# Attention of the second layer: 192 keys per 64 queries, values stationary, heads outermost, and half of its output projection inside the attention

## The chip, the cores and the metric

One NeuronCore of a Trainium2 chip runs one program. The metric is the device time of one execution in microseconds, lower is better; before the change it is 2493.94 us, the median of 3 runs (2492.28 to 2496.45).

## What is computed

The reference is one inference step of a two-layer encoder on 1024 new frames of one stream and 64 frames of a running stream, 1088 rows of 1024 features. Layer 0 mixes differential attention and causal pooling, layer 1 is sliding-window attention with 16 query heads on 2 key/value heads of 64 and a sink per head; each layer ends in a gated ConvFFN. What matters here is layer 1:

```python
def swa_prompt(q, k, v, sink):          # chunks of 64 queries, each sees 3 chunks of keys: 192
    ...
    kb, vb = band(k), band(v)
    ...
    mask = (key_pos >= 0)[:, None, None, None, :]
    out = sink_attend(qc, kb, vb, sink, mask)
def sink_attend(q, k, v, sink, mask):   # softmax over the keys and one sink logit
    ...
    p = jax.nn.softmax(jnp.concatenate([s, sk], axis=-1), axis=-1)[..., :-1]
    return jnp.einsum('...kgqj,...jkd->...qkgd', p.astype(v.dtype), v)
# odd_mixer: return o @ w_out (1024 x 1024), added to the residual
```

The 64 sample rows see 128 cached keys and their own 64. Everything is float32.

## The kernel before

Activations lie transposed in SBUF, 8 tiles of 128 features by 1088 rows, each as a high part (`xhi`, float32r) and a low part (`xlo`). A projection is three products for each k tile, high by high, high by low and low by high (`products`, L229), in three column chunks of 364, 364 and 360; one unit of eight k tiles is 72 matmuls into three PSUM banks, and the next unit uses three others. Each engine has a program of its own, and counted semaphores are the only order between them.

Layer 1's attention is cut into 36 batches, `BATCHES` (L368): a row tile t (eight of 128 rows, one of 64, t = 8) by a group b of four heads, with t outermost. A batch goes through the engines in a software pipeline of steps q:

- TensorE: `odd_scores(q)` (L2260), 4 float32 matmuls with 128 queries stationary against 256 keys (128 for t = 0, 192 for t = 8), each of them issued as two instructions, and for t below 8 two bf16 matmuls that add the mask (L2283); on even steps `odd_rows` (L2323), 4 transposes of finished output rows; `odd_probs(q-1)` (L2293), 8 transposes of probabilities; `odd_values(q-2)` (L2305), 8 float32 matmuls with the transposed probabilities stationary and 64 value columns moving.
- VectorE: `odd_max(q)` (L1639: the maximum over PSUM, then three small instructions for the sink), `odd_rows_lo`, `odd_probs_last` (L1721, a copy out of PSUM), `odd_den` (L1700), `odd_out` (L1708, the division by the denominator).
- ScalarE: `odd_rows_hi`, `odd_probs_first` (L1171, a copy), `odd_exps(q)` (L1157, 4 exponentials and one of the sinks).
- GpSimd does nothing in this stage. SyncE issues the weight loads in program order (`out_weights`, L525).

The scores have two pairs of PSUM banks, taken in turn; the transposed probabilities have one bank for each key tile, the output of the values one bank (6), the transposed rows one bank (7). On step 1 ScalarE and VectorE also rotate the last query tile (`swap_bias(9)`, L1104, and `query_rope(9)`, L1676). After the last batch, `out_projection` (L2033) runs 8 units of 8 k tiles with weights of 1024 columns a partition, split by ScalarE and VectorE while the unit before runs. Layer 0 already does half of its own projection (k tiles 4 to 7) inside its attention, one chunk in two halves at a time, through bank 7, each chunk added to the residual by VectorE (L1355).

Of the kernel before, what the change touches and what calls it, by code (L numbers as in the profile page):

```python
# [58 lines left out]
def build(nc, io):  # L59
    ctx = ExitStack()  # L60
    with ctx:
# [48 lines left out]
        kc2n = at("kc2n", RK, [P, P])  # L110
# [8 lines left out]
        whi_op = [at("whi_op0", R1 + 61440, [P, 2, HK, P], F32R), at("whi_op1", R0 + 48128, [P, 2, KT, P], F32R)]  # L119
        wlo_op = [at("wlo_op0", R1 + 65536, [P, 2, HK, P], F32R), at("wlo_op1", R0 + 56320, [P, 2, KT, P], F32R)]  # L120
# [29 lines left out]
        E2 = at("E2", RW + 8192, [P, 2, 4, 256])  # L150
        PT2 = at("PT2", RW + 16384, [P, 2, 2, 4, P])
        oN2 = at("oN2", o + 16384, [P, D])
# [37 lines left out]
        sinkb = small("sinkb", [P, C_H])  # L190
        e_off = o
# [43 lines left out]
        def S(name):  # L235

            if name not in made:
# [6 lines left out]
                       "in_rope": 8, "in_rz": 8, "in_sw": 8, "op_raw0": 64, "op_raw1": 64, "op_hi": 8, "op_lo": 8, "op_mm": 8, "op_mid": 0,  # L244
# [123 lines left out]
        BATCHES = [(t, b) for t in range(RT) for b in range(4)]  # L368
        WIN = [(P, 256)] + [(0, 256)] * 7 + [(0, C_CACHE + DEC)]
        NQ = len(BATCHES)  # L370

        def key_tiles(t):
            return [kt for kt in range(2) if WIN[t][0] < (kt + 1) * P]
        OFILL = [sum(len(key_tiles(t)) for t, _ in BATCHES[:q]) for q in range(NQ + 1)]
# [64 lines left out]

        def odd_rows_hi(act, f):  # L440

            t, j = f // 2, f % 2
            nr = ROWS[t]
            act.wait_ge(S("om_tr"), f + 1)
            nc.scalar.copy(xn1[0][:, 4 * j:4 * j + 4, P * t:P * t + nr],
                           PS[:, 7, :].rearrange("p (k r) -> p k r", k=4)[:, :, 0:nr]).then_inc(S("om_hi"), 1)

        STEPS = NQ + 4  # L450

        def rows_step(q):

            return (q - 4) // 2 if q >= 4 and q % 2 == 0 and (q - 4) // 2 < 2 * RT else None
# [6 lines left out]
        def _(sp):  # L461
# [63 lines left out]
            def out_weights(o):  # L525
                t, l, nk, raw = o["tag"], o["l"], len(o["ks"]), o["raw"]
                src = o["w"].rearrange("(k p) n -> p k n", p=P)
                for u in range(2):
                    if l == 0:
                        sp.wait_ge(S("kc_ev"), 3)  # L530
                    else:
                        reached(sp, 1, "in_lo", 9 + u)
# [197 lines left out]
        def _(act):  # L730
# [426 lines left out]
            def odd_exps(q):  # L1157
# [3 lines left out]
                if q >= 2:  # L1161
                    act.wait_ge(S("o_tr"), OFILL[q - 1])
# [1235 lines left out]
```

## Time and profile before

| what | value |
|---|---|
| median of 3 runs | 2493.94 us |
| the profiled execution's own time | 2496.16 us |
| its span | 2494.4 us |
| mean granted TensorE clock | 0.986 |
| TensorE matmul busy | 2426.9 us (97%) |
| VectorE busy | 1405.2 us (56%) |
| ScalarE busy | 812.1 us (33%) |
| GpSimd busy | 162.1 us (6%) |

The profile is one execution; 1.8 us lie outside its span. TensorE's busy time is the union of its matmuls; weight loads are a row of their own. Layer 1's attention runs from 1415.8 us, its first scores, to 1576.1 us, where the out projection starts, and that ends at 1673.9 us with the first product of the ConvFFN.

### The profile page before, as it was taken

What the parts mean: (1) busy time and instruction counts of PE and PEld (TensorE: products, weight loads), DVE (VectorE), ACT (ScalarE), POOL (GpSimd) and SP (SyncE); (2) the same over time, 40 slices, a digit from 0 to 9 for tenths busy, and PEclk for the clock granted to TensorE, in tenths of its full rate; (3) what the DMA queues carried; (4) which work ended last, traced back from release to release, by engine and by line L of the source; (5) the groups of instructions that cost most, each with busy time, mean ns of one, the idle gap of its engine ahead of it and who ended that gap; (6) DMA issues with size and microseconds to landing.
All of it is one profiled execution on the core that took longest, in us unless ns stands there. A gap on an engine that the chain in (4) does not pass through costs nothing.

```text
span 2494.4 us, 36339 instructions
## 1 busy us (share of the span) xinstructions
PE 2426.9 (97%) x14953; PEld 2357.6 (95%) x14953; DVE 1405.2 (56%) x1993; ACT 812.1 (33%) x1403; POOL 162.1 (6%) x107
## 2 busy tenths in 40 slices
PE   8998898999999999999999899999999999999998
PEld 7998676999999999999999788899999999999998
DVE  4445666665555565555565577445555565555557
ACT  5323566332222222222245467223221222212124
POOL 3435001000000000000040000000000000000003
PEclk9999999999999999999999999999999999999999
DMA  5112100211111111111011000111111111011101
GB/s 153 52 52 72 31 14 10 68 51 51 50 50 37 47 34 50 34 50 51 18 39 50 21 2 1 43 59 51 51 50 50 34 35 49 34 50 50 50 1 74
DMA packets 107873, 110.44 MB, mean 44 GB/s; under 512 B 3161, under 2 KB 97792, under 8 KB 107789
## 3 DMA queue, kind: packets, MB, share of 16 engines
q1 hardware_dynamic: 102852, 106.81, 13.5%
q10 hardware_dynamic: 4936, 2.47, 0.4%
q8 instruction: 58, 0.95, 0.2%
q14 instruction: 27, 0.21, 0.0%
HBM read 99.92 MB, written 9.42 MB: 44 GB/s over the span
## 4 chain that ended last, share of the span: by engine, by line
PE 91%; DVE 4%; ACT 3%; POOL 1%; issue 1%; ACTq 0%; POOLq 0%; DVEq 0%
PE PS L229 77%; PE PS L2319 2%; PE PS L1932 2%; PE PS L364 1%; PE PS L2274 1%; PE PS L2302 1%; PE PS L1966 1%; PE PS L1950 1%; PE PS L2122 1%; PE PS L2173 1%; DVE nm L1363 1%; PE PS L1863 1%; ACT zs_e L806 1%; ACT E L877 1%; PE PS L2332 0%
## 5 line engine op out<-in xcount | busy, mean ns | idle before, releaser
L229 PE MATMUL PS<-xhi,uphi_f 128*128 128x364 f32 x2064 | 457.7, 330 | 0.5 <-issue 0.5
L229 PE MATMUL PS<-xhi,uplo_f 128*128 128x364 f32 x2064 | 456.3, 330 | 0.0
L229 PE MATMUL PS<-xlo,uphi_f 128*128 128x364 f32 x2064 | 456.1, 329 | 0.0
L229 PEld LDWEIGHTS PS<-xhi,uphi_f 128*128 128x128 f32 x2064 | 358.9, 188 | 1.7 <-issue 0.7
L229 PEld LDWEIGHTS PS<-xlo,uphi_f 128*128 128x128 f32 x2064 | 358.9, 188 | 0.0
L229 PEld LDWEIGHTS PS<-xhi,uplo_f 128*128 128x128 f32 x2064 | 358.9, 188 | 0.0
L1567 DVE TENSOR_TENSOR resid<-PS,resid 128x728 f32<-128x728 f32 x320 | 216.8, 719 | 181.7 <-PE PS L229 181.7
L229 PE MATMUL PS<-hhi_f,dhi_f 128*128 128x364 f32 (+1 forms) x1008 | 223.1, 330 | 2.2 <-DVE hlo_f L1238 2.2
L229 PE MATMUL PS<-hlo_f,dhi_f 128*128 128x364 f32 (+1 forms) x1008 | 222.7, 329 | 0.0
L229 PE MATMUL PS<-hhi_f,dlo_f 128*128 128x364 f32 (+1 forms) x1008 | 222.7, 329 | 0.0
L1006 ACT COPY edge<-ext_f 128x4 f32 (+1 forms) x86 | 17.1, 199 | 533.5 <-DVE ext_f L1493 533.5
L229 PE MATMUL PS<-xhi,whi 128*128 128x364 f32 (+1 forms) x816 | 183.0, 333 | 0.4 <-DVE wlo L1238 0.4
L229 PE MATMUL PS<-xlo,whi 128*128 128x364 f32 (+1 forms) x816 | 180.6, 330 | 0.0
L229 PE MATMUL PS<-xhi,wlo 128*128 128x364 f32 (+1 forms) x816 | 180.3, 329 | 0.0
L1501 DVE SCALAR_TENSOR_TENSOR c_f<-ext_f,par,c_f 128x1090 f32<-128x1090 f32 x86 | 116.3, 1352 | 109.9 <-ACT c_f L732 109.9
L229 PEld LDWEIGHTS PS<-hhi_f,dhi_f 128*128 128x128 f32 x1008 | 175.4, 188 | 2.5 <-DVE hlo_f L1238 2.5
L229 PEld LDWEIGHTS PS<-hlo_f,dhi_f 128*128 128x128 f32 x1008 | 175.3, 188 | 0.0
L229 PEld LDWEIGHTS PS<-hhi_f,dlo_f 128*128 128x128 f32 x1008 | 175.2, 188 | 0.0
L1488 DVE COPY ext_f<-par 128x2 f32 (+1 forms) x86 | 14.5, 169 | 242.6 <-PE PS L229 242.6
L229 PEld LDWEIGHTS PS<-xhi,whi 128*128 128x128 f32 x816 | 141.1, 188 | 2.4 <-DVE wlo L1238 1.0
L229 PEld LDWEIGHTS PS<-xlo,whi 128*128 128x128 f32 x816 | 142.2, 189 | 0.0
L229 PEld LDWEIGHTS PS<-xhi,wlo 128*128 128x128 f32 x816 | 141.9, 188 | 0.0
(299 smaller groups left out, 3232.9 us busy)
## 6 DMA issues: line engine op xcount, KB each, us to landing
graw<-in_w_up SPq DMA_DIRECT2D x22, 1024.0 KB, 5.0
vraw<-in_w_up SPq DMA_DIRECT2D x22, 1024.0 KB, 5.0
draw<-in_w_down SPq DMA_DIRECT2D x22, 1024.0 KB, 4.9
wraw<-in_w_in_even SPq DMA_DIRECT2D x16, 512.0 KB, 3.8
wraw<-in_w_in_odd SPq DMA_DIRECT2D x10, 512.0 KB, 4.3
wraw<-in_w_out_odd SPq DMA_DIRECT2D x8, 512.0 KB, 3.9
out_y_prompt<-yN SPq DMA_DIRECT2D x8, 512.0 KB, 2.8
xnat<-in_x_prompt SPq DMA_DIRECT2D x3, 1024.0 KB, 6.2
```

The costliest lines, as they stand in the source:

```text
L229: last = nc.tensor.matmul(PS[:, 3 * s + c, 0:width], w, x[:, a:a + width], start=(k == 0 and n == 0), stop=(k == nk - 1 and n == 2))
L364: last = nc.tensor.matmul(PS[:, 7, 0:width], w[:, u % 2, n, :], y, start=(n == 0 and m == 0), stop=(n == HK - 1 and m == 2))
L806: last = nc.scalar.copy(zs_e[32 * c:32 * c + 32, :], z_e[32 * (c ^ 1):32 * (c ^ 1) + 32, :])
L877: nc.scalar.activation(E[0:nq, p % 2, m, 0:L], score_banks(p, m), ACT.Exp, bias=nm[0:nq, p % 2, m:m + 1], accum_out=sums[0:nq, p % 2, m:m ...
L1363: nc.vector.tensor_reduce(nm[0:nq, p % 2, m:m + 1], score_banks(p, m), AX_X, ALU.max, negate=True).then_inc(S(f"at_max{m}"), 1)
L1501: nc.vector.scalar_tensor_tensor(out=c, in0=e[:, 1:EXT - 1], scalar=par[:, 3 * l, bass.ds(col + 44, 1)], in1=c, op0=ALU.mult, op1=ALU.add) ...
L1567: last = tt(dst, src, dst, ALU.add)
L1863: last = nc.tensor.matmul(PS[:, c, 0:width], w[:, 0, k, :], x, start=(k == 0 and n == 0), stop=(k == KT - 1 and n == 2))
L1932: last[m] = nc.tensor.matmul(outs[m], qT[half, h, rows_of(t)], keys, start=True, stop=not masked)
L1950: last = nc.tensor.transpose(PS[0:w, 4 + F % 2, i * P:i * P + nq], comb[0:nq, p % 2, a:a + w], ident[0:nq, 0:nq])
L1966: last = nc.tensor.matmul(out, AT[0:w, p % 2, b * P:b * P + nq], v, start=b == 0, stop=b == n - 1)
L2319: last = nc.tensor.matmul(PS[0:nq, 6, i * C_DH:(i + 1) * C_DH], PT2[0:bs, v, kt, i, 0:nq], vals, start=kt == kts[0], stop=kt == 1)
```

## The change

Batches are now ordered by heads: b = 2, 3, 0, 1 outermost, t innermost. Every 64 queries get their own 192 keys, so that the masks go away; the window of t = 0 is two pieces (64 keys for the first 64 queries, 128 for the others). GpSimd divides the probabilities by their denominator before they are transposed (`odd_normalise`, one multiplication of 128 partitions by 4 x 192, two for t = 0). The values are stationary and the transposed probabilities move, 128 columns at a time, so the output comes out transposed and needs no further transposes; for the second 64 queries the keys start 64 later, for which two DMAs make a shifted copy of the values (`vS`). The output of a batch is split into high and low parts straight from bank 6. Half of the out projection (k tiles 4 to 7, 24 chunks in 48 halves of 6 products) runs inside the attention, three halves a step from step 23 to 38, and the out projection proper keeps k tiles 0 to 3. The values run one step later than before (q-3), the transposes too (q-2), and the exponentials have three buffers.

```diff
-        BATCHES = [(t, b) for t in range(RT) for b in range(4)]
+        BATCHES = [(t, b) for b in (2, 3, 0, 1) for t in range(RT)]
...
+        def query_chunks(t):
+            return (0, 1) if t < 8 else (0,)
+        def window(t):
+            return [(slice(0, 64), 128, 192), (slice(64, 128), 64, 192)] if t == 0 else [(slice(0, ROWS[t]), 0, 192)]
...
+        FO_START = 23
+        FO_AT = {q: list(range(3 * (q - FO_START), 3 * (q - FO_START) + 3)) for q in range(FO_START, FO_START + 2 * FO // 3)}
+        FO_READY = {18: 0, 19: 1}
+        FO_READY.update({FO_START + 2 * w - 2: w for w in range(2, KT)})
...
-                dict(x=xn1, y=xn0, w=io["w_out_odd"][0], gain=P_NF1, n=3, l=1, tag="op", ks=[4, 5, 6, 7, 0, 1, 2, 3], raw=wraw)]
+                dict(x=xn1, y=xn0, w=io["w_out_odd"][0], gain=P_NF1, n=3, l=1, tag="op", ks=[0, 1, 2, 3], raw=wraw_h)]
...
     SyncE
+            sp.dma_start(vS[0:64, 0:8, :], v2N[64:128, 0:8, :]).then_inc(S("vs_in"), 16)
+            sp.dma_start(vS[64:128, 0:7, :], v2N[0:64, 1:8, :]).then_inc(S("vs_in"), 16)
...
     GpSimd
+            def odd_normalise(q):
+                t, b = BATCHES[q]
+                if q:
+                    pool.wait_ge(S("o_norm"), q)
+                pool.wait_ge(S("o_rd"), 2 * q + 2)
+                for rows, c0, c1 in window(t):
+                    e = E2[rows, q % 3, :, c0:c1]
+                    last = nc.gpsimd.tensor_tensor(e, e, rd2[rows, q % 2, :].unsqueeze(2).to_broadcast([rows.stop - rows.start, 4, c1 - c0]),
+                                                   ALU.mult)
+                last.then_inc(S("o_norm"), 1)
...
     ScalarE
             for q in range(STEPS):
                 if q < NQ:
+                    odd_exps(q, (0, 1))
+                if 2 <= q < NQ + 2:
+                    odd_probs_main(q - 2)
+                if q < NQ:
+                    odd_exps(q, (2, 3))
+                    odd_sink(q)
                 if q == 1:
                     swap_bias(9)
+                if 3 <= q < NQ + 3:
+                    odd_out_hi(q - 3)
+                if q in FO_READY:
+                    fo_hi(FO_READY[q])
...
     VectorE
+            def odd_out_lo(q):
+                t, b = BATCHES[q]
+                dve.wait_ge(S("om_hi"), q + 1)
+                split_lo(xn1[1][:, 2 * b:2 * b + 2, rows_of(t)],
+                         PS[:, 6, 0:256].rearrange("p (j q) -> p j q", j=2)[:, :, 0:ROWS[t]],
+                         xn1[0][:, 2 * b:2 * b + 2, rows_of(t)]).then_inc(S("om_lo"), 1)
+            def fo_add(j):
+                a, width = CHUNKS[j % 3]
+                reached(dve, 1, "pq_mm", j + 1)
+                h = H[:, j // 3 % KT, a:a + width]
+                tt(h, PS[:, 7, 0:width], h, ALU.add).then_inc(S("pq_ev"), 1)
+            def fo_lo(w):
+                reached(dve, 1, "pq_hi", w + 1)
+                split_lo(folo[:, w % 2], foraw[:, w % 2], fohi[:, w % 2]).then_inc(S("pq_lo"), 1)
             for q in range(STEPS):
+                for i in FO_AT.get(q - 1, ())[1:]:
+                    if i % 2:
+                        fo_add(i // 2)
                 if q < NQ:
                     odd_max(q)
+                if q >= 4:
+                    odd_out_lo(q - 4)
+                for i in FO_AT.get(q, ())[:1]:
+                    if i % 2:
+                        fo_add(i // 2)
                 if 1 <= q <= NQ:
                     odd_den(q - 1)
+                if 2 <= q < NQ + 2:
+                    odd_probs_rest(q - 2)
                 if q == 1:
                     query_rope(9)
+                if q in FO_READY:
+                    fo_lo(FO_READY[q])
...
     TensorE
+            def odd_scores(q):
+                t, b = BATCHES[q]
+                v = q % 2
+                if t == 0:
+                    reached(pe, 1, "in_rope", 2 * b + 3)
+                if q >= 2:
+                    pe.wait_ge(S("o_exp"), q - 1)
+                for jj in range(2):
+                    for c in query_chunks(t):
+                        rows, c0, c1 = (slice(64 * c, 64 * c + 64), *window(t)[c if t == 0 else 0][1:])
+                        for par_ in range(2):
+                            half = slice(64 * par_, 64 * par_ + 64)
+                            ...
+                            last = nc.tensor.matmul(PS[rows, 2 * v + par_, jj * 192 + c0:jj * 192 + c1],
+                                                    q2T[half, 2 * b + jj, P * t + 64 * c:P * t + 64 * c + 64],
+                                                    keys, start=True, stop=True, skip_group_check=True)
+            def odd_values(q):
+                t, b = BATCHES[q]
+                v, dims = q % 2, slice(b // 2 * C_DH, (b // 2 + 1) * C_DH)
+                pe.wait_ge(S("o_tevm"), q + 1)
+                pe.wait_ge(S("o_tevr"), q + 1)
+                if q >= 1:
+                    pe.wait_ge(S("om_lo"), q)
+                ...
+                for n, (c, probs_t, vals) in enumerate(work):
+                    for par_ in range(2):
+                        out = PS[64 * par_:64 * par_ + 64, 6, 0:256].rearrange("p (j q) -> p j q", j=2)[:, :, 64 * c:64 * c + 64]
+                        last = nc.tensor.matmul(out, vals, probs_t[:, 2 * par_:2 * par_ + 2, 64 * c:64 * c + 64],
+                                                start=n == 0, stop=n == len(work) - 1, skip_group_check=True)
+            def fo_half(i):
+                j, half = i // 2, i % 2
+                w, c = j // 3, j % 3
+                a, width = CHUNKS[c]
+                if half == 0:
+                    if c == 0:
+                        reached(pe, 1, "pq_lo", w + 1)
+                    if j == 0:
+                        pe.wait_ge(S("om_lo"), 2 * RT)
+                    if j:
+                        reached(pe, 1, "pq_ev", j)
+                ...
             for q in range(STEPS):
                 if q < NQ:
                     odd_scores(q)
+                if q in FO_AT:
+                    fo_half(FO_AT[q][0])
+                if 2 <= q < NQ + 2:
+                    odd_probs(q - 2)
+                if q in FO_AT:
+                    fo_half(FO_AT[q][1])
+                if 3 <= q < NQ + 3:
+                    if q == 3:
+                        pe.wait_ge(S("vs_in"), 32)
+                    odd_values(q - 3)
+                if q in FO_AT:
+                    fo_half(FO_AT[q][2])
```

`work` holds, for each 64 queries, the values of 128 keys against the main transposed probabilities (PTm) and those of 64 keys against the rest (PTr): 8 matmuls a batch, 16 instructions.

## Rows read from the trace of the kernel before

**Rows 1.** Windows: us, busy of PE, PEld, DVE, ACT, POOL (instructions), granted clock, DMA, GB/s.
```profile
1426.30:1439.90 13.60, 8.91 (x45) 7.54 (x46) 10.41 (x25) 4.66 (x23) 0.00 (x0) 0.50 0.01 1
1439.90:1548.90 109.00, 108.89 (x944) 96.42 (x943) 83.85 (x225) 75.41 (x280) 0.00 (x0) 1.00 0.01 2
1569.60:1579.90 10.30, 8.27 (x37) 6.88 (x36) 1.26 (x3) 1.32 (x2) 0.00 (x0) 0.50 0.15 45
1579.90:1673.90 94.00, 94.00 (x566) 94.00 (x566) 35.38 (x35) 21.66 (x20) 0.00 (x0) 1.00 0.11 34
```
**Rows 2.** Timeline, TensorE, one batch: start us, us, engine, line, operation, idle before.
```profile
1481.31 1.14 PE L2274 MATMUL PS<-kd,q2T 64*128 64x256 f32 x8
...
1482.48 1.09 PE L2302 MATMUL PS<-ident,E 128*128 128x128 f32 x8
...
1483.41 1.90 PE L2319 MATMUL PS<-v2N,PT 128*128 128x64 f32 x16
...
1485.24 1.14 PE L2274 MATMUL PS<-kd,q2T 64*128 64x256 f32 x8
...
1486.41 0.66 PE L2332 MATMUL PS<-ident,oN 128*128 128x128 f32 x4
```
**Rows 3.** Timeline, VectorE and ScalarE in the same batch.
```profile
1482.59 1.22 DVE L1645 TENSOR_REDUCE m<-PS 128x4 f32<-128x1024 f32 x1 [0.75 <-PE PS L2283]
...
1484.20 0.68 DVE L1729 COPY PT<-PS 128x512 f32<-128x512 f32 x1
1484.32 0.47 ACT L1164 ACTIVATE E<-PS,nm 128x256 f32<-128x256 f32 x1 [0.51 <-DVE nm L1654]
```
**Rows 4.** Timeline, the batches of the 64 sample rows (t = 8).
```profile
1551.64 0.87 PE L2274 MATMUL PS<-kds,q2T 64*64 64x192 f32 x8
...
1552.55 0.95 DVE L1645 TENSOR_REDUCE m<-PS 64x4 f32<-64x768 f32 x1 [0.38 <-PE PS L2274]
...
1561.22 0.32 PE L2319 MATMUL PS<-v2N,PT 64*64 64x64 f32 x2
...
1561.47 0.33 PE L2319 MATMUL PS<-vc,PT 128*64 128x64 f32 x2
...
1567.48 0.37 ACT L445 CAST xhi<-PS 128x256 fp32r<-128x256 f32 x1 [0.44 <-PE PS L2332]
...
1567.98 0.41 DVE L1238 TENSOR_TENSOR xlo<-PS,xhi 128x256 fp32r<-128x256 f32 x1
```
**Rows 5.** Scores of 128 keys: in the timeline, and in the view of their line (min/median/max ns).
```profile
1416.36 0.70 PE L2274 MATMUL PS<-kd,q2T 64*128 64x128 f32 x8
...
L2274 PE MATMUL PS<-kd,q2T x256: 272/376/792, 1415.8 to 1548.5; 64*128 64x256 f32 x112, 64*128 64x128 f32 x16
```
**Rows 6.** Timeline, the start of the stage.
```profile
1417.79 0.37 ACT L1164 ACTIVATE E<-PS,nm 128x128 f32<-128x128 f32 x1 [8.08 <-DVE nm L1654]
...
1420.91 4.83 ACT L732 ACTIVATE zs_o<-z_o,par 32x1088 f32<-32x1088 f32 x4
...
1429.57 0.68 DVE L1645 TENSOR_REDUCE m<-PS 128x4 f32<-128x512 f32 x1
```
**Rows 7.** GpSimd multiplications by a broadcast operand: groups by form; one in the timeline.
```profile
L717 POOL TENSOR_TENSOR oN<-oN,rso 128x512 f32<-128x512 f32 x5 | 6.0, 1234 | 186.7 <-DVE rso L1407 186.7
...
31.53 1.90 POOL L644 TENSOR_TENSOR wraw<-wraw,par 128x1024 f32<-128x1024 f32 x1 [8.81 <-DMA wraw<-in_w_in_even]
```
**Rows 8.** The tile v2N: the store that SyncE issues right behind the two new DMAs.
```profile
L595 SPq DMA_DIRECT2D out_swa_v_prompt<-v2N x1: 584/584/584, 1370.4 to 1370.4; - x1
```
**Rows 9.** Layer 0's half slices: split of 128x512 weights, addition to the residual (ns).
```profile
L861 ACT CAST whi_op<-wraw_h x2: 622/622/623, 397.9 to 403.5; 128x512 fp32r<-128x512 f32 x2
L1238 DVE TENSOR_TENSOR wlo_op<-wraw_h,whi_op x2: 682/682/682, 400.2 to 405.9; 128x512 fp32r<-128x512 f32 x2
...
L1355 DVE TENSOR_TENSOR resid<-PS,resid x24: 518/528/539, 272.3 to 431.5; 128x364 f32<-128x364 f32 x16, 128x360 f32<-128x360 f32 x8
```
**Rows 10.** Timeline, the first products of the out projection.
```profile
1576.09 1.27 PE L229 MATMUL PS<-xhi,whi_op 128*128 128x364 f32 x3 [0.92 <-DVE xlo L1238]
```

More of the change, by code:

```diff
@@ L190, in build @@
         sinkb = small("sinkb", [P, C_H])
+        nsink = small("nsink", [P, C_H])
         e_off = o
@@ L1154, in _, with odd_exps @@
             swap_bias(8)
[L1157 removed]
+            def odd_exps(q, heads):
                 t, b = BATCHES[q]
[L1159 to L1169 removed]
@@ new lines, in odd_exps @@
+                if heads[0] == 0:
+                    act.wait_ge(S("o_nm"), q + 1)
+                    if q >= 3:
+                        act.wait_ge(S("o_trr"), q - 2)
+                for i in heads:
+                    for rows, c0, c1 in window(t):
+                        last = nc.scalar.activation(E2[rows, q % 3, i, c0:c1],
+                                                    PS[rows, 2 * v + i // 2, (i % 2) * 192 + c0:(i % 2) * 192 + c1],
+                                                    ACT.Exp, bias=nm2[rows, v, i:i + 1], scale=C_DH ** -0.5,
+                                                    accum_out=sum2[rows, v, i:i + 1])
@@ L1640, in odd_max @@
                 t, b = BATCHES[q]
[L1641 removed]
+                nq, v = ROWS[t], q % 2
                 dve.wait_ge(S("o_s"), q + 1)
@@ L2267, in odd_scores @@
                 for jj in range(2):
-                    for par_ in range(2):
-                        half = slice(64 * par_, 64 * par_ + 64)
-                        if t < 8:
-                            keys = kd[half, b // 2, (t - 1) * P + c0:(t - 1) * P + c1]
-                        else:
-                            keys = kds[half, b // 2, 0:c1]
-                        last = nc.tensor.matmul(PS[0:nq, 2 * v + par_, jj * 256 + c0:jj * 256 + c1], q2T[half, 2 * b + jj, rows_of(t)],
-                                                keys, start=jj == 0, stop=t == 8 and jj == 1, skip_group_check=True)
@@ new lines, in fo_half @@
+            def fo_half(i):
[9 more added lines that the diff above has]
+                        reached(pe, 1, "pq_ev", j)
+                for n in (2 * half, 2 * half + 1):
+                    x = [xn1[i][:, HK + n, a:a + width] for i in range(2)]
+                    for m, (wt, y) in enumerate(((fohi, x[0]), (fohi, x[1]), (folo, x[0]))):
+                        last = nc.tensor.matmul(PS[:, 7, 0:width], wt[:, w % 2, n, :], y,
+                                                start=(n == 0 and m == 0), stop=(n == HK - 1 and m == 2))
+                if half:
+                    last.then_inc(S("pq_mm"), 1)
```

239 lines of the change are left out of this document (98 added, 141 removed).

## The prediction

> **What bounds the kernel now.** I read the windows of the stage first, then one batch in the timeline, then the other engines in it. TensorE is busy 108.89 us of the 109.0 between 1439.9 and 1548.9, at a granted clock of 1.00 [rows 1], so the attention is bound by TensorE's work. One batch is 1485.24 - 1481.31 = 3.93 us: scores and mask until 1482.48 (1.17), 8 transposes (to 1483.41, 0.93 with what overlaps), 16 value instructions (1.9); every second batch adds four more transposes (0.44), so 4.15 on average [rows 2]. VectorE and ScalarE have room: 83.85 and 75.41 of 109 us [rows 1]. The out projection is bound by TensorE too: 94.0 us with 566 matmuls, 0.166 each [rows 1], 12.0 us for a unit of 72, 6.0 for one of 36, 1.0 for a half of 6. From first scores, 1415.8, to the end of the projection, 1673.9, are 258.1 us; only this is touched.
>
> **What the change does to TensorE's work.** The products stay: 48 us move from the projection into steps 23 to 38. The attention's own work falls, if small tiles run side by side. Scores: the batches of 64 rows show four turns of two row halves, 192 keys, in 0.87 us [rows 4]; new batches have twice the instructions, half of them on the other 64 output columns. Side by side that is the same, 0.65 us from one start to the next and 0.91 to the maximum; one after the other it is 0.65 more. Masks and the row transposes (0.44 every second batch) go. The 8 transposes stay, 0.9. Values: 16 instructions of 128 moving columns. A turn of 128 columns is (0.70 - 0.27) / 4 = 0.11 us [rows 5]; in pairs on two column halves 8 turns or 0.9, singly 1.8, against 1.9 before. A change of tile shape costs TensorE a drain: a pair of instructions that should need at most 0.11 takes 0.25 to the next shape [rows 4], so 0.15. There are three a batch (to the transposes, to the values, to their 64-key part), four or five with slices between. Together 2.9 us a batch against 4.15, or 4.4 if nothing overlaps sideways. No row here has tiles on both column halves, so both stay as bounds; I take the overlap, since the row halves do overlap [rows 4, 5].
>
> The Trainium skill says it directly (TensorEngine Tiling, Key Properties): tiles run loads and matmuls in parallel, and switching the mode drains the engine. The drain agrees with the rows; the sideways overlap no row shows.
>
> **The new wait.** The work is not what ends a step. Values(q-3) waits for om_lo of batch q-4, because bank 6 is single. That split stands in VectorE's step q behind the maximum of q, which waits for the scores of q, which TensorE starts only after values(q-4). The circle: scores to maximum 0.91 [rows 4]; from the maximum to the next large instruction 1484.20 - 1482.59 = 1.61, of which the maximum 1.22, now 0.95, and one of the small ones (0.08) gone: 1.26 [rows 3, 4]; the split 0.41 [rows 4]; about 0.05 for the signal; values with their inner drain 1.05. Sum 3.7 us a step, 0.8 of it with TensorE idle. What lies beside it: ScalarE, 75.41 / 109 x 4.15 = 2.9 us a batch before [rows 1], now with shorter exponentials (0.47 for 256 keys, 0.37 for 128 [rows 3, 6]) and a copy of 256 columns a batch (0.37 [rows 4]) for one of 512 in two: 2.9 again. GpSimd multiplies 768 columns, between the 1.23 for 512 and the 1.90 for 1024 [rows 7]: 1.6. It starts when the reciprocal is ready, about 2.9 after the scores start, and ends about when the transposes of the next step want it; it may last 0.8 longer, the idle time, before it counts. The two DMAs that copy the values stand in SyncE's order before a store of 1370.4 [rows 8], and step 3 needs them after 1430: 60 us of cover; without it they would cost their few us once. The clearing of acc by GpSimd moves behind the last values, beside the first unit of the projection, whose first sum is 6 us later.
>
> **The weights of the slices.** Each FO_READY step ends with fo_lo on VectorE, which waits for fo_hi on ScalarE, behind the high split of q-3, behind values(q-3). At steps 18 and 19 this delays the next maximum: to 1.26 + 2.1 + 0.5 + 0.3 + 0.62 + 0.68, about 5.1, and 6.3 where t = 0 has eight exponentials; together +4. At 25, 27, ... 35 the third half of the step also waits for the addition of its predecessor, behind that fo_lo: TensorE stands after the values for 0.37 + 0.62 + 0.68 + 0.53 [rows 4, 9], 2.2 us.
>
> **The sum.**
> - Start: max of the third batch was at 1429.6, behind the rotation of the last queries (4.83 on ScalarE, then 3.8 on VectorE) [rows 6]. The first batch now has eight exponentials and the second 192 keys: +1.4, so 1431.0.
> - To step 23, 21 steps: 21 x 3.7 = 77.7; 1.5 less for the short batches t = 8 and t = 0, 1.5 less while the pipeline fills, 4 more for the weights: 78.7. The clock is at 0.50 after that pause, as before until 1439.9 [rows 1]; two steps are then bound by twice the work, +3. Scores of step 23 at 1511.9.
> - Steps 23 to 35: work 2.9 + 3.0 + switches 0.5 = 6.4; six of them 6.4 + 2.2 less what overlaps, 8.4. 7 x 6.4 + 6 x 8.4 = 95.2, with t = 0's exponentials 96.
> - Steps 36 to 38: nine halves 9.0, transposes 1.3, values 2.5, switches and short waits 3: 16.
> - Projection: 8 x 6.0 = 48.
> - End 1511.9 + 96 + 16 + 48 = 1671.9, 2.0 earlier than 1673.9. Before, the projection started at 1576.09 after 6 us of tail at half clock [rows 1, 10]; that gain is in this.
> - Clock: a pause of 2.2 us in six steps. The stage before fell to 0.50 with TensorE busy 8.27 of 10.3 us and small tiles [rows 1]. If no pause lowers it, nothing is lost; if each does, and the next 1.3 us of work (a slice, the start of the scores) take twice as long, 6 x 1.3 = 8. I take 3.
>
> So +1.0 us: 2497.2 for the profiled execution (2496.16, span 2494.4), which lay 2.2 above the median; for the median 2495.
>
> **Rivals.**
> - *The column halves don't overlap.* Values +0.9, scores +0.65, each in the circle: values alone 23 x 0.85 + 13 x 0.6 = 27 us, 2522; both 44 us, 2539; scores alone 2511. For it: no row shows sideways overlap. Against: the row halves of [rows 4, 5] do run side by side, eight instructions in the time of four turns. It decides as soon as a turn of the values is above 0.15 us. Chance 0.13.
> - *The clock falls in the paused steps* and takes some transposes and slices with it: +8 instead of +3, and 2 more for a spell at steps 18 to 20: 2502. Chance 0.20. For it: the 0.50 of [rows 1], where TensorE was busy 0.8 of the time. Against: 6.2 of those 8.4 us are work, and the slices are full-size products.
> - *The circle is shorter than summed*, down to TensorE's own work: 3.0 instead of 3.7 us in 20 steps, 14 us: 2481. Its place is the wait of values on the split (L1238); it decides if scores to split take under 1.9 us where I sum 2.6. For it: the maximum may begin before the last turn of the scores drains. Against: every term is a row, and all stand in program order. Chance 0.15.
> - My forecast, 0.52, own range 2486 to 2504.
>
> By a rule of the Trainium skill (TensorE: Matmul & The Clock Gate, Packing small matmuls) a weight load overlaps a running matmul only in another row group; the two column halves share one, so this is the first rival's mechanism.
> The same section gives 2.38 times for three column tiles, which speaks for the forecast.
>
> **How the numbers follow.** A difference of 0.2% is 5 us, about what a measurement of this kernel can tell. Of the forecast's 0.52 a quarter lies below 2489 and a quarter above 2499. Faster: 0.15 + 0.13 = 0.28. Slower: 0.13 + 0.17 + 0.13 = 0.43. Same: 0.29. The range 2482 to 2513 leaves out most of the first rival and half of the third. Cases of both signs share the chance; the likeliest one's own range is above.
>
> **What would show it.** Right: steps 5 to 17 at 3.7 us with TensorE's idle time ended by VectorE's xlo split (L1238), values of 16 instructions in about 1.1 us, GpSimd about 1.6 us a batch and no wait on it; steps with slices alternating 6.4 and 8.4; steps 18 and 19 at 6.3 and 5.1; the projection in units of 6.0. Wrong: values of 1.8 us or more; a GpSimd instruction above 2.4 us and transposes that wait for it; a clock at 0.50 in the middle of the stage; steps at 3.0 without idle time.

## The result and the profile after

The changed kernel takes **2512.57 us** (median of four runs, 2511.23 to 2515.43) against 2494.36 us for the kernel before in the same series: ratio **1.0075, 95% interval 1.0057 to 1.0092**. It is slower by 18 us. The forecast was 2495 us, range 2482 to 2513, with 0.29 on no change and 0.43 on slower. The time is inside the range, at its very end, but the case I held for the likeliest ended at 2504, and it is not what happened.

The profiled execution of after took 2511.23 us (span 2509.4, mean granted clock 0.980; before: 2494.4 and 0.986). Of the 15.0 us between the spans, 14.4 lie in the one stage that is touched, from the first scores to the end of the out projection:

| | first scores | first slice | projection starts | projection ends | stage |
|---|---|---|---|---|---|
| before | 1415.78 | none | 1576.09 | 1673.88 | 258.1 |
| after | 1415.14 | 1519.98 | 1639.07 | 1687.68 | 272.5 |
| forecast | 1415.8 | 1512.9 | 1623.9 | 1671.9 | 256.1 |

First the windows of the changed kernel, with the columns of [rows 1]: attention without slices, two stretches behind step 19, the steps with slices, and the projection. A granted clock of 0.50 is the lower of TensorE's two levels (1.2 GHz of 2.4); I call it the half clock.

```profile
1443.50:1462.50 19.00, 14.39 (x193) 10.80 (x193) 12.44 (x36) 12.81 (x55) 7.33 (x5) 1.00 0.01 2
...
1501.00:1518.00 17.00, 14.01 (x108) 9.82 (x108) 9.84 (x28) 8.03 (x35) 4.58 (x4) 0.50 0.11 32
1501.50:1508.00 6.50, 4.58 (x39) 3.33 (x40) 3.71 (x10) 2.97 (x12) 1.64 (x2) 0.50 0.13 40
...
1520.00:1639.00 119.00, 101.42 (x822) 81.17 (x821) 51.38 (x130) 42.93 (x167) 21.60 (x16) 0.94 0.05 14
1639.10:1687.70 48.60, 48.14 (x290) 47.87 (x288) 32.95 (x38) 19.39 (x20) 0.01 (x1) 1.00 0.14 43
```

Before, TensorE was busy 108.89 of 109.0 us in the attention [rows 1]. Now it is busy 14.39 of 19.0, so it no longer bounds a step; and in the 119 us of the steps with slices it stands 17.6 us. The projection of four k tiles is 48.6 us, where 48 was summed.

Next one step of the changed kernel in the timeline (start us, us, engine, line), the counterpart of [rows 2, 3]:

```profile
1481.06 0.44 PE L2377 MATMUL PS<-PTm,v2N 128*64 128x128 f32 x4 [0.89 <-DVE xlo L1287]
...
1481.30 0.42 PE L2377 MATMUL PS<-PTm,vS 128*64 128x128 f32 x4
...
1481.65 0.44 PE L2377 MATMUL PS<-PTr,v2N 64*64 64x128 f32 x4
...
1481.92 0.37 PE L2332 MATMUL PS<-kd,q2T 64*64 64x192 f32 x1
...
1482.02 0.28 PE L2377 MATMUL PS<-PTr,vS 64*64 64x128 f32 x2
1482.13 0.82 PE L2332 MATMUL PS<-kd,q2T 64*64 64x192 f32 x14
...
1483.03 0.96 DVE L1695 TENSOR_REDUCE m<-PS 128x4 f32<-128x768 f32 x1 [1.25 <-PE PS L2332]
...
1484.30 0.42 DVE L1287 TENSOR_TENSOR xlo<-PS,xhi 128x256 fp32r<-128x256 f32 x1
...
1484.86 0.44 PE L2377 MATMUL PS<-PTm,v2N 128*64 128x128 f32 x4 [0.89 <-DVE xlo L1287]
...
1485.14 1.47 POOL L738 TENSOR_TENSOR E<-E,rd 128x768 f32<-128x768 f32 x1 [2.34 <-DVE rd L1758]
```

From values to values it is 1484.86 - 1481.06 = 3.80 us. Follow the ring in it: values at 1481.06, the next scores from 1481.92, the maximum at 1483.03, the split at 1484.30 (1.27 behind the maximum), values at 1484.86. TensorE's last wait, 0.89 us, is ended by the split. That is the wait that the prediction named, with its 0.8. The 16 value instructions start within 1.0 us, and the next scores begin 0.86 us behind the first of them. Four instructions, two for each column half, take 0.24 us from their start to the start of the next four (1481.06 to 1481.30); one after the other, at the 0.11 of [rows 5] each, they would take 0.44. So the column halves overlap, and the first rival is out. GpSimd works 1.47 us a batch and waits 2.34.

The same view where a split of weights stands in the step; first step 19, then step 25:

```profile
1500.07 0.37 ACT L1215 CAST xhi<-PS 128x256 fp32r<-128x256 f32 x1
1500.33 0.62 ACT L1224 CAST fohi<-foraw 128x512 fp32r<-128x512 f32 x1
1500.99 0.69 DVE L1287 TENSOR_TENSOR folo<-foraw,fohi 128x512 fp32r<-128x512 f32 x1 [4.01 <-ACT fohi L1224]
1501.60 0.95 DVE L1695 TENSOR_REDUCE m<-PS 128x4 f32<-128x768 f32 x1
...
1503.42 0.70 PE L2377 MATMUL PS<-PTm,v2N 128*64 128x128 f32 x4 [4.58 <-DVE xlo L1287]
...
1538.20 0.69 DVE L1287 TENSOR_TENSOR folo<-foraw,fohi 128x512 fp32r<-128x512 f32 x1 [2.35 <-ACT fohi L1224]
1538.81 0.53 DVE L1781 TENSOR_TENSOR resid<-PS,resid 128x364 f32<-128x364 f32 x1
...
1539.39 0.43 PE L2396 MATMUL PS<-xhi,fohi 128*128 128x364 f32 x1 [2.16 <-DVE resid L1781]
```

VectorE stands in its order for 4.01 us until ScalarE's copy of the weights is there; the next maximum, the next split of the output and so TensorE's values are queued behind it. TensorE is without work for 4.58 us. Its clock falls within this wait, at 1500.9, and stays at 0.50 until 1518.0 (the window of 17.00 us above). In step 25 the third half slice waits 2.16 us for the addition that stands behind such a split.

The waits of the changed kernel, 1425 to 1640 us (engine and line, waited for; us in total, times, longest):

```profile
DVE folo L1287 <- ACT fohi L1224: 21.8, 8, 4.0
...
PE PS L2377 <- DVE xlo L1287: 18.0, 16, 4.6
PE PS L2396 <- DVE resid L1781: 17.3, 14, 3.7
```

Two losses are seen: the closed chain of waits through the split of the output (the circle of the prediction; I call it the ring), and the eight waits of VectorE for a copy. The experiments ask what each is worth, and what the clock adds. The profiled executions begin the stage anywhere from 1411.9 to 1419.6 us, so I compare the length of the stage in the traces (first scores to end of projection) and quote the medians beside it.

### The profile page after: what moved, and what is told of

Its sections match the earlier page's. It is cut to its first block, busy times and chain, and to the rows that moved or that the text cites. A ratio compares the mean times of both kernels' runs of the same rounds, so it can differ in the third digit from the quotient of the medians.

```text
span 2509.4 us, 36673 instructions
## 1 busy us (share of the span) xinstructions
PE 2402.7 (96%) x15073; PEld 2310.8 (92%) x15073; DVE 1397.9 (56%) x1976; ACT 815.9 (33%) x1465; POOL 214.9 (9%) x147
## 4 chain that ended last, share of the span: by engine, by line
PE 89%; DVE 6%; ACT 3%; issue 1%; POOL 1%; DMA 0%; ACTq 0%; POOLq 0%; DVEq 0%
PE PS L234 75%; PE PS L2396 2%; PE PS L1986 2%; PE PS L369 2%; PE PS L2377 2%; PE PS L2332 1%; PE PS L2020 1%; DVE m L1695 1%; PE PS L2004 1%; PE PS L2176 1%; PE PS L2227 1%; DVE nm L1412 1%; ACT E L1187 1%; ACT zs_e L826 1%; PE PS L1917 0%
## 5 line engine op out<-in xcount | busy, mean ns | idle before, releaser
L1026 ACT COPY edge<-ext_f 128x4 f32 (+1 forms) x86 | 17.1, 199 | 532.0 <-DVE ext_f L1542 532.0
L234 PE MATMUL PS<-xhi,whi 128*128 128x364 f32 x744 | 167.0, 333 | 0.4 <-DVE wlo L1287 0.4
L234 PE MATMUL PS<-xlo,whi 128*128 128x364 f32 x744 | 164.8, 330 | 0.0
L234 PE MATMUL PS<-xhi,wlo 128*128 128x364 f32 x744 | 164.5, 330 | 0.0
L1059 ACT CAST dhi_f<-draw 128x2048 fp32r<-128x2048 f32 x22 | 42.0, 1911 | 296.2 <-PE PS L234 296.2
L234 PEld LDWEIGHTS PS<-xhi,whi 128*128 128x128 f32 x744 | 128.6, 188 | 2.4 <-DVE wlo L1287 1.0
L234 PEld LDWEIGHTS PS<-xhi,wlo 128*128 128x128 f32 x744 | 129.5, 189 | 0.0
```

What stands on the lines that cost most here:

```text
L234: last = nc.tensor.matmul(PS[:, 3 * s + c, 0:width], w, x[:, a:a + width], start=(k == 0 and n == 0), stop=(k == nk - 1 and n == 2))
L1059: nc.scalar.copy(b.dhi[:, :, :], draw[:, :, :]).then_inc(S(f"{t}_dhi"), 1)
```

## The experiments

### The new attention with the old projection

```diff
-        FO_AT = {q: list(range(3 * (q - FO_START), 3 * (q - FO_START) + 3)) for q in ...}
-        FO_READY = {18: 0, 19: 1}
+        FO_AT = {}
+        FO_READY = {}
...
-    n=3, l=1, tag="op", ks=[0, 1, 2, 3], raw=wraw_h
+    n=3, l=1, tag="op", ks=[4, 5, 6, 7, 0, 1, 2, 3], raw=wraw
```

> The new attention (64-query column halves, 192 keys, GpSimd's division, values stationary) with the output projection put back as the kernel before has it: eight k tiles at once, after the attention. Theory (the circle scores, maximum, split, values sets the step at 3.8 us, and the loss of the change lies in the half slices): steps of 3.8 us from step 3 to step 35, one stretch of about 7 us at the half clock near 1467 us, the attention over near 1567 us, the whole projection 97.8 us as before, and so the feed-forward part starting near 1666 us, 8 us before the 1673.9 of the kernel before: 2486 to 2489 us, ratio 0.997. From this the half slices cost 20 to 25 us in the changed kernel beyond what they save. Rival (the rewrite of the attention is what costs, by its small tiles and the clock): the attention ends no earlier than the 1576 us of the kernel before, 2494 us or more, ratio 1.000 or above.

Measured: 2503.55 us, ratio 1.0025 (1.0013 to 1.0036). Stage 267.1 us, against 258.1 before and 272.5 with the change. The ring's 3.81 us came as expected, the time did not: the rewritten attention is by itself slower than the old one, by 9 us; the time is the rival's. So the theory's sum fell, though not its ring. From the maxima in the two traces: from the first to the one of batch 4 it takes 3.0 us more; from batch 4 to 32 it takes 112.4 us against 115.3, not the 106 of 28 steps at 3.8, since the steps behind the short batches (t = 8, t = 0) are long (5.2 and 4.5 us behind the first pair), in part in stretches at the half clock; from batch 32 to 35 it takes 17.5 us against 11.2, the two steps that also split the first projection weights (1024 columns each in this kernel) taking 6.07 us each: they too stand in a ring without slack now; and the rest up to the projection takes 1.6 us more. The projection is 98.8 us, 1.0 more. The half slices therefore lose 5.5 us more (272.5 against 267.1) where I had expected 20 to 25.

### The ring

The same kernel with the values going to banks 6 and 7 in turn:

```diff
-                if q >= 1:
-                    pe.wait_ge(S("om_lo"), q)
+                if q >= 2:
+                    pe.wait_ge(S("om_lo"), q - 1)
...
-                        out = PS[64 * par_:64 * par_ + 64, 6, 0:256]...
+                        out = PS[64 * par_:64 * par_ + 64, 6 + v, 0:256]...
```

> As whole_projection (2503.6 us, steps of 3.81 us at the full clock), but the values go to bank 6 and to bank 7 in turn, so that they wait for the split of two batches before and not for the last one's. Theory (the circle scores, maximum, split, values sets the 3.81 us): the 0.9 us of idle time ahead of the values goes, steps of 3.1 to 3.4 us, and TensorE's denser work also loses some of the four stretches at the half clock: 15 to 22 us less, 2482 to 2488 us. Rival (another ring sets the step, such as the division on GpSimd or the exponentials, and the split only ends last): steps of 3.7 to 3.8 us, 2501 to 2504 us.

Measured: 2483.28 us, ratio 0.9942 (0.9926 to 0.9959), and the stage 247.9 us: 19 us less for one bank, as the theory had it. Waits in the attention, first of whole_projection:

```profile
PE PS L2366 <- DVE xlo L1276: 32.4, 30, 3.1
...
PE PS L2337 <- POOL E L727: 10.2, 6, 8.4
```

and then of whole_two_banks:

```profile
POOL E L727 <- DVE rd L1747: 85.6, 35, 10.0
...
PE PS L2337 <- POOL E L727: 23.1, 15, 8.4
```

The wait of the values on the split, 32.4 us, is gone from the list. What ends last now is GpSimd's division, ahead of the transposes (L2337), in every second step:

```profile
1444.57 0.66 PE L2337 MATMUL PS<-ident,E 128*128 128x128 f32 x4 [0.87 <-POOL E L727]
...
1447.41 0.66 PE L2337 MATMUL PS<-ident,E 128*128 128x128 f32 x4
...
1451.20 0.66 PE L2337 MATMUL PS<-ident,E 128*128 128x128 f32 x4 [0.87 <-POOL E L727]
```

Steps alternate 2.84 and 3.79, 3.3 on average. The 2.84 is TensorE's own work (between 1446.45 and 1449.29 it is busy 2.84 us), which I had summed as 2.9. So the ring is shown, and the single bank 6 is what closes it.

### The splits of the slices' weights

Three edits move them. **One step later** for the third slice on:

```diff
-        FO_READY.update({FO_START + 2 * w - 2: w for w in range(2, KT)})
+        FO_READY.update({FO_START + 2 * w - 1: w for w in range(2, KT)})
```

> The slices' weights from the third on are split one step later, at 26, 28, ... 36 instead of 25, 27, ... 35, so that the split and the addition into H no longer stand in one step of VectorE, and the split no longer in the t = 0 step 27. Theory (the third half slice of the odd steps waits for the addition behind the split): odd steps from 8.4 to 9.0 us down to 6.5 to 7.0, even ones from 6.5 to about 7.0: 9 to 11 us off, 2502 to 2504 us. Rival 1 (the splits cost the same wherever they stand, since ScalarE's and VectorE's time is on the circle): 2510 to 2514 us. Rival 2 (the weights now come too late for the first half slice of the odd step): slower, 2515 us or more.

Measured: 2492.78 us, ratio 0.9988 (0.9979 to 0.9998). Twice what was expected, 20 us in the median, 18 in the stage (254.5). Yet VectorE's waits for the copy are all still there, 21.9 us where the changed kernel has 21.8; what went is TensorE's wait for the addition, 17.3 us before:

```profile
DVE folo L1287 <- ACT fohi L1224: 21.9, 8, 4.0
...
PE PS L2396 <- DVE resid L1781: 5.4, 11, 1.1
```

Behind the split of an even step too stands an addition, but the half slice that needs it comes only behind the scores of the next step, and TensorE waits 1.1 us at most. Nor does the clock fall in the steps with slices.

**All of each split on GpSimd**, behind the division of the batch before:

```diff
+            def fo_split(w):
...
+                nc.gpsimd.tensor_copy(fohi[:, w % 2], foraw[:, w % 2]).then_inc(S("pq_hi"), 1)
+                reached(pool, 1, "pq_hi", w + 1)
+                nc.gpsimd.tensor_tensor(folo[:, w % 2], foraw[:, w % 2], fohi[:, w % 2].bitcast(F32),
+                                        ALU.subtract).then_inc(S("pq_lo"), 1)
...
+                if q + 1 in FO_READY:
+                    pool.wait_ge(S("o_norm"), q + 1)
+                    fo_split(FO_READY[q + 1])
...
-                if q in FO_READY:
-                    fo_hi(FO_READY[q])
...
-                if q in FO_READY:
-                    fo_lo(FO_READY[q])
```

> The changed kernel with both halves of each slice's split (the copy and the subtraction) moved from ScalarE and VectorE to GpSimd, behind the division of the step before, at the same steps 18, 19, 25, 27, ... 35. GpSimd was idle 2.3 us of each step of 3.8. Theory (the splits cost by standing in ScalarE's and VectorE's order, ahead of the next maximum and of the addition): steps 18 and 19 back to 3.8 us, odd steps from 8.4 to 9.0 down to 6.5 to 7.0, and without the pauses the stretches at the half clock behind them go: 2486 to 2493 us. Rival 1 (the weights' arrival and the third half slice's own wait cost, wherever the split is done): 2508 to 2513 us. Rival 2 (GpSimd takes over 2.3 us for the two and delays the division, which TensorE waits for): 2513 us or more.

Measured: 2485.84 us, ratio 0.9957 (0.9941 to 0.9974); stage 246.9, that is 25.7 us less than the changed kernel. Windows of this kernel, the steps with slices, which before this edit were 119 us:

```profile
1516.50:1614.90 98.40, 95.19 (x820) 76.58 (x821) 47.76 (x124) 39.83 (x160) 33.05 (x28) 1.00 0.06 17
```

98.4 us instead of 119: TensorE is busy 95.19 of them, at the full clock. From the maximum of step 18 to that of step 22 it is 17.1 us instead of 22.2. Together, 20.6 and 5.1, this is 25.7 us: the price of the splits as the change placed them, with what the half clock behind them costs.

**Both edits:**

> Both edits: the splits from the third slice on at 26, 28, ... 36, and all of them on GpSimd. Theory: steps 23 to 38 are already at TensorE's own work with the later splits alone (6.2 to 6.7 us a step), so only steps 18 and 19 gain, 5 us, and of the 17 us at the half clock behind them some 4 us: 2483 to 2488 us from the 2492.8 us of even_step_splits. Rival (the clock falls behind the light batches of steps 17 and 18 whatever is done): 2488 to 2490 us.

Measured: 2485.39 us, ratio 0.9956 (0.9939 to 0.9972), stage 248.7. No more than GpSimd alone: once VectorE doesn't wait, the step at which the split is issued makes no difference. The time is the theory's, 7 us below even_step_splits.

**The subtraction alone on GpSimd**, the copy left on ScalarE:

> The changed kernel with only the subtraction (folo) of each slice's split on GpSimd, behind the division of the same batch; the copy stays on ScalarE at its steps. Theory (most of the loss is VectorE standing still in its order until ScalarE's copy is there, 21.8 us over the eight splits, with the addition and the next maximum behind it): most of the 26.8 us of splits_on_gpsimd comes with this part alone, 2486 to 2493 us. Rival (the copy of 0.62 us on ScalarE, ahead of the next exponentials, costs as much as VectorE's wait): 2496 to 2503 us.

Measured: 2486.38 us, ratio 0.9960 (0.9948 to 0.9972), stage 247.3. ScalarE's part costs nothing that can be measured. But this edit takes VectorE's wait away and its 0.69 us of work too, and the next one tells them apart.

**The subtraction on VectorE, at the end of the next step:**

```diff
-                if q in FO_READY:
-                    fo_lo(FO_READY[q])
+                if q - 1 in FO_READY:
+                    fo_lo(FO_READY[q - 1])
```

> The changed kernel with the copy (fohi) on ScalarE at its steps, and the subtraction (folo) still on VectorE, but at the end of the next step (19, 20, 26, 28, ... 36), when the copy is long done. Nothing is taken off VectorE; only its wait for the copy goes. Theory (the wait costs, not the 0.4 to 0.6 us of the subtraction): steps 18 and 19 near 4.3 us, odd steps 6.2 to 6.5, even ones 6.7 to 7.0, few stretches at the half clock after 1520 us: 2486 to 2491 us, near subtraction_on_gpsimd's 2486.4. Rival (VectorE's work in the ring of 3.8 us costs as much as the wait): 2495 to 2503 us.

Measured: 2486.11 us, ratio 0.9964 (0.9949 to 0.9978), stage 248.1. Same instructions on the same engines, 26 us less (24.4 in the stage). Its waits in the same steps (1520 to 1620 us) no longer hold a line for folo, and of the 17.3 us that TensorE's slices waited for the addition 2.9 are left:

```profile
PE PS L2396 <- DVE resid L1781: 2.9, 8, 0.7
```

It was not the work: 248.1 is 1.2 us from the 246.9 with all of the split on GpSimd. Nor was it the waiting alone. The kernel even_step_splits kept every wait and had 18.0 of the 24.4 us; the other 6.4 are the wait as such, 3.9 from the maximum of step 18 to that of step 22 (22.2 to 18.3) and 2.5 in the steps with slices. The rest came from what stood behind the wait in VectorE's order: in odd steps the addition that TensorE's third half slice needs at once.

### The clock

A matmul of 384 columns that nothing uses, ahead of the values, in steps 3 to 22:

```diff
+                    if q < 23:
+                        nc.tensor.matmul(PS[:, 7, 0:384], ident[:, :], v2N[:, 0:3, :]..., start=True, stop=True)
                     odd_values(q - 3)
```

> One more matmul of 384 columns of 4-byte values (about 0.65 us at the full clock, into the bank that no one uses yet) in each of the steps 3 to 22, ahead of the values; its result is not used. Theory (the step is bound by the circle at 3.8 us and TensorE has 0.89 us of idle time there; the lighter load brings the stretch at the half clock near 1467 us): the steps at the full clock stay at 3.8 to 3.9 us, the 7 us at the half clock near 1467 us go, 2509 to 2513 us; if it also keeps the clock up in step 19, 2504 to 2506 us. Rival (TensorE's own work sets the step): each of the 20 steps longer by the filler's 0.6 us, 2524 us or more.

Measured: 2509.58 us, ratio 1.0054 (1.0037 to 1.0071), against 1.0075. Windows of this kernel:

```profile
1443.50:1462.50 19.00, 17.66 (x207) 12.37 (x204) 12.45 (x37) 12.90 (x57) 7.34 (x6) 1.00 0.01 2
1467.00:1473.50 6.50, 5.83 (x74) 4.09 (x75) 4.02 (x11) 3.91 (x20) 3.12 (x3) 1.00 0.00 0
...
1501.50:1508.00 6.50, 4.08 (x37) 2.94 (x38) 3.71 (x10) 2.98 (x12) 1.65 (x2) 0.56 0.14 43
1509.00:1516.00 7.00, 6.61 (x74) 4.36 (x73) 4.86 (x16) 4.83 (x23) 2.93 (x2) 0.99 0.13 36
```

3.3 us more of TensorE's time in 19.0, and the steps stay at 3.81 us: nothing shows better that TensorE doesn't bound them. The stretch at 0.50 near 1467 us is gone, the one of 17 us behind step 19 is 6.8 long. By the maxima, step 23 comes 2.4 us earlier after the first scores. So with the filler the clock does not fall near 1467 us, but the 24 us at the half clock in steps 10 to 22 cost little, 2 to 4 us (the filler itself takes 1 us in step 4). The stage in all is 273.1 us, no shorter, since the steps with slices, where the two kernels have the same instructions, came out 3.0 us longer:

```profile
1518.40:1640.30 121.90, 104.98 (x821) 84.48 (x822) 51.74 (x130) 43.19 (x166) 21.71 (x16) 0.90 0.05 14
```

The changed kernel has 0.94 and 119 us there. The filler's kernel has 23.9 us at the half clock in these steps, the changed one 13.6: 10.2 us more cost 3.0. Why the stretches there came out longer no run shows.

The same filler in all steps of whole_projection:

> whole_projection (2503.6 us) with the filler matmul of 384 columns in every step from 3 on, ahead of the values. Theory (of the 9 us by which whole_projection is behind the kernel before, the stretches at the half clock make a half; TensorE's idle time of 0.9 us a step holds the filler at no price): the stretches near 1467, 1501, 1539 and 1559 us go or shrink, steps at the full clock stay at 3.81 us, 4 to 7 us less, 2497 to 2500 us. Rival (the steps behind the light batches are long by ScalarE's and VectorE's work, not by the clock): 2502 to 2507 us.

Measured: 2503.23 us (2494.04 to 2505.67), ratio 1.0028 (1.0018 to 1.0038): no gain. In its trace the stage is 4.7 us shorter (262.3), 2 of it in the attention, and the rest of the span 3.7 longer. The runs spread wider than those of any other kernel; inconclusive as to time.

And the filler in even_step_splits:

> even_step_splits (2492.8 us) with the filler matmul of filler_matmul in steps 3 to 22. Theory (the stretches at the half clock come from TensorE's light work and cost some 0.3 of their length): the one near 1463 us goes and the one from 1497 us shrinks from 17 to 7 us, 2487 to 2490 us. Rival (at the half clock the circle is no longer than at the full one, since it is made of VectorE's and ScalarE's time): no change, 2492 to 2494 us.

Measured: 2491.29 us, ratio 0.9981 (0.9971 to 0.9991), against 0.9988: the intervals overlap, and 2491.3 lies between the two theories. In the traces the stretches went as expected (the first gone, 17 us down to 6.8), and the stage is 3.0 us shorter (251.5 against 254.5).

The first two slices' splits in steps 2 and 3, `FO_READY = {2: 0, 3: 1}`:

> The first two slices' weights are split in steps 2 and 3, while the attention is still filling, instead of in steps 18 and 19. Theory (the 4.6 us wait of the values at step 19 is what brings the 17 us at the half clock from 1501 us): both go, 4 us for the longer steps and 4 to 6 us for the clock, 2502 to 2505 us. Rival 1 (the clock falls there anyway, by the light attention work): only the 4 us, about 2508.5 us, with a stretch at the half clock still between 1490 and 1520 us. Rival 2 (the split's time is only moved, and is paid in the filling steps): 2511 us or more.

Measured: 2509.39 us, ratio 1.0053 (1.0037 to 1.0070), stage 275.5. The median is near rival 1's 2508.5; the trace, of the slowest of the four executions (2514.08), shows rival 2's mechanism: the maximum of step 7 came 3.6 us later after the first scores, steps 18 to 21 took 4.0 us less, and the maximum of step 23 came at 1520.1 in both traces. The wait moves with the split. The stretch at the half clock behind the short batches is still there (10 us from 1504), as rival 1 said, so it doesn't need the pause of step 19. The steps with slices have 23.9 us at the half clock and take 121.9 us from the maximum of step 23 to the projection, against 118.9, the same as with the filler.

### Both cures

The splits on GpSimd, and two banks in turn for the batches whose split is over before the half slices need bank 7:

```diff
+        def out_bank(q):
+            return 7 if q % 2 and q < 2 * RT else 6
...
-                if q >= 1:
+                if 2 <= q < 2 * RT + 1:
+                    pe.wait_ge(S("om_lo"), q - 1)
+                elif q > 2 * RT:
                     pe.wait_ge(S("om_lo"), q)
```

> Both cures in one kernel: the splits on GpSimd (splits_on_gpsimd, 2485.8 us), and the values of batches 0 to 17 in bank 6 and bank 7 in turn, until the half slices need bank 7 in step 23 (the batches from 18 on go to bank 6 alone). Theory (two separate losses, the circle in the steps without half slices and the splits in ScalarE's and VectorE's order): steps 5 to 20 fall from 3.81 us to the 3.3 us of whole_two_banks, 18 of them, some 8 to 10 us less; steps 23 to 38 stay at 6.2 to 6.7: 2475 to 2479 us, ratio 0.992. Rival (the two meet the same time, since the half slices start with step 23 whenever it comes and the splits of steps 18 and 19 take GpSimd from the division that the shorter step now needs): 2483 to 2487 us.

Measured: **2474.32 us** (five runs, 2472.51 to 2475.10), ratio **0.9920 (0.9907 to 0.9934)**: 20 us faster than the kernel before, 38 faster than the change, and a little better than the theory's 2475. Windows:

```profile
1443.50:1462.50 19.00, 15.88 (x226) 11.77 (x224) 13.64 (x40) 15.88 (x71) 7.82 (x6) 1.00 0.01 3
1504.60:1603.00 98.40, 95.20 (x822) 76.57 (x821) 47.77 (x124) 39.90 (x160) 32.98 (x28) 1.00 0.06 17
```

The stage is 237.3 us. The two losses add: 25.7 for the splits and 9.6 for the ring ahead of step 23. From 1438.7 us on the clock stays at 1.00 through the whole stage, without any filler.

## Why the prediction was right or wrong

The step that failed is the price of the slices' splits, "six of them 6.4 + 2.2 less what overlaps, 8.4" and "4 more for the weights", 12 + 4 us, at most 19 with the clock: splits_on_gpsimd, which takes them out of the way, shows 25.7. With it failed the sum of the attention ahead of step 23, which was 7.8 us too short. That the time still lies in the range is luck: no case of the forecast that the runs left standing gives 2512.

- **TensorE's work: right.** 2.9 us a batch was summed; 2.84 is the shorter step of the full batches in whole_two_banks. The column halves overlap, and the masks and row transposes are gone. The drain of 0.15 fits only as a term of this sum; inside the values the third group of four starts 0.35 us behind the second where the second starts 0.24 behind the first, which is 0.11.
- **The new wait: right in place, right in size.** 3.7 us a step forecast, 3.80 measured, TensorE idle 0.89 for 0.8, ended by the split. Over 21 steps the 0.1 is 2 us. What I did not work out was what it meant: a ring of 3.7 us has no slack, so whatever stands in VectorE's order ahead of the maximum or of the split goes straight into the time. I priced the exponentials of t = 0 and the splits one by one, and gave 1.5 us back for short batches; in fact the steps behind them were longer (5.09 and 4.51 us instead of 3.8).
- **"Start +1.4": 2.7 measured.** The third maximum came at 16.5 us after the first scores (15.2 forecast).
- **Scores of step 23 at 1511.9: they came at 1519.0.** The largest parts are steps 18 to 21, 22.2 us where I had 18.8, the ring's 0.1 (2 us) and the steps behind the first short batches (2 us). Within the 22.2 the splits cost 3.9, against the 18.3 of whole_projection, which has none (5.1 against splits_on_gpsimd, where the half clock is shorter); 4 was forecast. The six terms listed for it add up to 5.5, not to the 5.1 written; with them it would have been 4.7. What was left out is the length of the steps behind the short batches: from batch 4 to 23 whole_projection takes 76.6 us, where 19 steps of 3.8 are 72.2. Two stretches at the half clock, 6.8 and 17 us long, lie there, where the forecast had no clock term. Steps 18 and 19 took 7.46 and 5.57 us, forecast 6.3 and 5.1.
- **"Steps 23 to 35 = 96, 36 to 38 = 16": the term that was mis-sized most.** From scores 23 to the projection I had 112 us, of which some 12 were for the waits behind the splits, so 100 for the work; without those waits it measures 99.4 (splits_on_gpsimd, 1515.5 to 1614.9). The work was right. With them it is 120.0: the six splits cost 20.6, where the forecast had 12 and 3 more for the clock. The wait that I had named is 2.16 us long where I said 2.2, and odd steps without a fall of the clock are 8.43 and 8.48 where I said 8.4. But three odd steps hold a stretch of 3.4 us at the half clock and take 11.5 (with t = 0's exponentials ahead of ScalarE's copy), 9.0 and 10.3. Six odd steps at 8.4 to 8.5 instead of 6.2 make 13 us; the other 7 stand in steps 27, 29, 33 and the stretch behind 35, with the exponentials of t = 0 and the half clock. The clock's part of it is some 4 us by an estimate from filler_matmul (3.0 us for 10.2 more at the half clock, here 13.6), so the forecast's "I take 3" was not far off. The rival that had the clock fall in the paused steps (+8, +2 behind step 19) has the clock where the trace has it, but by itself it was 10 us short.
- **The sum.** Forecast for the stage 256.1 (with the clock's 3, 259.1), measured 272.5: about 8 us ahead of step 23, 5 to 8 behind it, and 0.6 in the projection. All misses have one sign. The splits in total: forecast 4 + 12, at most 19 with the clock, measured 25.7.
- **GpSimd and the DMAs: right.** 1.47 us a batch (1.6 forecast), not on the path as long as the ring is there; the copies of the values never ended a wait.
- What stays open: how much of the 20.6 us is clock and how much wait. The four stretches at the half clock in the steps with slices last 13.6 us together, so the clock can have cost at most 6.8 of them; the 4 us above are an estimate. Every cure of the waits removed the stretches too, and the filler couldn't stand there, since it needs bank 7. Nor does a run separate the exponentials of t = 0 in step 27 (11.5 us) from its stretch at the half clock.

## What to carry to other kernels

When a wait with a buffer count of one closes a ring, find the ring's length before summing costs: what stands on its path is paid in full, what stands beside it is not (the filler on TensorE and the moved subtraction on VectorE cost about 1 us each in all). It is cheaper to open the ring (a second bank, here 19 us) than to trim it. In an engine that works in order, don't put an operation that needs another engine's result ahead of one that a third engine waits for: the same subtraction at the end of the next step was worth 26 us, though it lasts 0.69, and 18 of it (in the stage) came with even_step_splits, which leaves the wait as it is and only moves it to a step where nobody wants the addition behind it yet. Don't price a stretch at the half clock by its length: here 17 us less of it gave back 2.4, and 10 us more cost 3.0.

## What the runs showed of the hardware

- Tiles on the two column halves overlap, 16 value instructions starting within 1.0 us, though they share their rows. By the Trainium skill (TensorE: Matmul & The Clock Gate, Packing small matmuls) a weight load overlaps a running matmul only in another row group, which would have made it the first rival's case; the measurement decides against it for these tiles. The same section also names a load into the background weight buffer as one that is pulled ahead, and which of the two happens here no run shows.
- GpSimd takes 0.61 us for the copy of 128x512 and 1.29 for the subtraction, where VectorE takes 0.69 for the subtraction. In five of the eight splits of subtraction_a_step_later the two engines worked at the same time and both were slower; one of them in the timeline:

```profile
1537.12 1.81 POOL L738 TENSOR_TENSOR E<-E,rd 128x768 f32<-128x768 f32 x1 [5.15 <-DVE rd L1758]
...
1537.48 1.99 DVE L1287 TENSOR_TENSOR folo<-foraw,fohi 128x512 fp32r<-128x512 f32 x1
```

  The subtraction takes 1.99 us instead of 0.69, the division 1.81 instead of 1.47. In two others, beside the shorter division of t = 0, the subtraction took 0.67. It cost nothing here: the steps with slices are as long as in splits_on_gpsimd (98.3 us from the maximum of step 23 to the projection in both).
- A stretch at the half clock cost far less than half its length where VectorE and ScalarE set the step: filler_matmul had 17.1 us less of it ahead of step 23 and got back 2.4 us. In the steps with slices, where TensorE has more work, three stretches of 3.4 us stand in odd steps that are 0.5 to 3.1 us longer than those without (the longest also holds the exponentials of t = 0), and filler_matmul and early_slices, each with 10.2 us more at the half clock there, are both 3.0 us longer.
